# Hybrid decoder layer on eight cores: earlier issue of the last input weights, another split of the pooling read-out, a third staging buffer, meta scores in 32-column pieces

### Which function is being tuned?

```python
def hybrid_layer(h, ...):                       # D = 1024, 16 query heads, 4 KV heads of 64, window 128
    z = rms_norm(h, norm_mix_g) @ w_in          # columns: pool 1024, q 1024, k 256, v 256, two gates of 1024
    pooled = multiscale_pool(z_pool)            # causal means over 2/4/8/16 tokens, minus the token
    mixed = einsum("blgc,gcd->blgd", pooled, pool_w)
    y_pool = (mixed * pool_scale) @ w_pool_br
    y_attn = sliding_window_attention(q, k, v, sinks, rel_bias) @ w_attn_br   # 16 meta keys + 2 blocks of 128
    merged = sigmoid(z_gp) * y_pool + sigmoid(z_ga) * y_attn
    h = h + merged @ w_out
    u2 = rms_norm(h, norm_mlp_g)
    return h + square(relu(u2 @ w_up)) @ w_down
# then a final rms_norm; the 16 meta tokens are dropped
```

### What was edited?

The twelfth piece of `w_in` is issued right after the eleventh; the squares of tile 1 come after it on GpSimd, and the three bias tables no longer wait for the tenth piece. The 512 KB load into `gfin` moves behind tile 0. ScalarE reads out five pooling groups in eight and VectorE three, and two groups use other banks. The fold has three staging buffers instead of two, and its 16 groups begin two gates later and end with two per gate. Meta scores use four matmuls of 32 output rows for two of 64. The mean-squares product goes ahead of projection group z4, and one row scaling (`u2_rows`) ahead of the last attention read-out. The constants are packed more closely.

```diff
-        ((("z", 3), ("v", 0)), (("z", 4), ("r", 0))),
+        ((("z", 3), ("v", 0)), (("r", 0), ("z", 4))),
...
-P_BANK = (2, 3, 4, 1, 0, 2, 1, 3)
-P_ACT, P_DVE = (0, 3, 5, 6), (1, 2, 4, 7)
+P_BANK = (2, 3, 4, 1, 0, 2, 3, 4)
+P_ACT, P_DVE = (0, 1, 2, 5, 6), (3, 4, 7)
...
-    cbs = [sqj, HF[:, 14336:15360]]
+    cbs = [sqj, HF[:, 14336:15360], HF[:, 15360:16384]]
...
             def meta_scores(t, b, bk):
                 take(bk)
-                for p in range(2):
-                    ins = e.matmul(bank(bk)[64 * p:64 * p + 64, :], lhsT=KTm[:, p, :],
+                for kvh in range(4):
+                    p, r = divmod(kvh, 2)
+                    ins = e.matmul(bank(bk)[32 * kvh:32 * kvh + 32, :], lhsT=KTm[:, p, 32 * r:32 * r + 32],
                                    rhs=QO[:, t % 2, 4 * p:4 * p + 4, b * 128:(b + 1) * 128], start=True, stop=True,
-                                   tile_position=(0, 64 * p))
+                                   tile_position=(0, 32 * kvh))
...
                         gate_group(t + 1, c)
                         if t + 1 == nt - 1:
-                            cb_group(c, 6 + c % 2)
+                            for n in (() if c < 2 else (c - 2,) if c < 14 else (2 * c - 16, 2 * c - 15)):
+                                cb_group(n, 6 + n % 2)
...
-                if kc >= 2 and half == 0:
-                    e.wait_ge(d_cs[kc % 2], 16 * (kc // 2))
-                e.tensor_copy(out=cbs[kc % 2][:, half * 512:(half + 1) * 512], in_=bank(6 + n % 2)).then_inc(v_cb, 1)
+                if kc >= 3 and half == 0:
+                    e.wait_ge(d_cs[kc % 3], 16 * (kc // 3))
+                e.tensor_copy(out=cbs[kc % 3][:, half * 512:(half + 1) * 512], in_=bank(6 + n % 2)).then_inc(v_cb, 1)
...
             ab_gate(1, 0, 2)
+            u2_rows(0, 1)
             attn_out(nt - 1, 3)
-            u2_rows(0, 1)
...
-                if i == len(PIECES) - 1:
-                    square_sums(1)
-                    e.wait_ge(d_tc, 16)
                 e.dma_start(out=wA[:, off:off + n], in_=win_d[:, off:off + n], max_dma_last_dim=8192).then_inc(d_w[i], 16)
...
+            square_sums(1)
             e.wait_ge(d_w[len(PIECES) - 1], 16)
...
             load_x(1)
-            e.wait_ge(d_w[9], 16)
             e.dma_start(out=tabp, in_=tabp_d).then_inc(d_tp, 16)
             e.dma_start(out=tabm, in_=tabm_d).then_inc(d_tm, 16)
             e.dma_start(out=tabc, in_=tabc_d).then_inc(d_tc, 16)
-            e.dma_start(out=gfin[:], in_=pwT_d[:, 0:1024]).then_inc(d_pwf, 16)
             for t in range(nt - 1):
+                if t == 1:
+                    e.dma_start(out=gfin[:], in_=pwT_d[:, 0:1024]).then_inc(d_pwf, 16)
```

More of the change, by code:

```diff
@@ L95, in build_program @@
     tabm_d = nc.dram_tensor("tab_meta", [128, 1024], F32, kind="ExternalInput").ap()
-    cst_d = nc.dram_tensor("cst", [128, 1344], F32, kind="ExternalInput").ap()
+    cst_d = nc.dram_tensor("cst", [128, 896], F32, kind="ExternalInput").ap()
     out_d = nc.dram_tensor("out", [TOK, D], F32, kind="ExternalOutput").ap()
@@ L108, in build_program @@
     ub = A("ub", [128, 2, D], BF16)
-    cb = A("cb", [128, 1472], BF16)
+    cb = A("cb", [128, 1024], BF16)
     gfin = A("gfin_sb", [128, D], F32)
@@ L169, in build_program @@
     tabc = HF[:, 0:4096].bitcast(F32)
[L171 to L175, removed]
+    Pm = cb[:, 0:576].rearrange("p (g n) -> p g n", g=4)
+    ones = cb[:, 576:640]
+    onesm = cb[:, 640:768]
+    ident = cb[:, 768:896]
+    mean = cb[:, 896:1024]
     g_mlp = scl[:, 16:24].unsqueeze(2).broadcast_to([128, 8, 128])
@@ L222, in build_program @@
         d_ps, d_os = S("d_ps"), [S("d_os0"), S("d_os1")]
-        d_cs, d_r = [S("d_cs0"), S("d_cs1")], [S(f"d_r{i}") for i in range(4)]
+        d_cs, d_r = [S(f"d_cs{i}") for i in range(3)], [S(f"d_r{i}") for i in range(4)]
         d_ga2, d_gp2, d_p2, d_o2 = S("d_ga2"), S("d_gp2"), S("d_p2"), S("d_o2")
@@ L349, in pool_group @@
                 ins.then_inc(p_pl, 1)
-                freed[bk] = (a_pl, 4 * t + P_ACT.index(c) + 1) if c in P_ACT else (v_pl, 4 * t + P_DVE.index(c) + 1)
+                freed[bk] = (a_pl, 5 * t + P_ACT.index(c) + 1) if c in P_ACT else (v_pl, 3 * t + P_DVE.index(c) + 1)
             def gate_group(t, c):
@@ L696, in norm2 @@
                 if n == 0:
-                    e.wait_ge(d_cs[0], 64)
+                    e.wait_ge(d_cs[0], 48)
                 if n == TB:
@@ L1128, in _ @@
                     e.wait_ge(d_x[3], 16)
-                if i == len(PIECES) - 1:
-                    square_sums(1)
-                    e.wait_ge(d_tc, 16)
                 e.dma_start(out=wA[:, off:off + n], in_=win_d[:, off:off + n], max_dma_last_dim=8192).then_inc(d_w[i], 16)
                 if i == 3:
-                    e.dma_start(out=cb[:, 0:1344], in_=cst_d, max_dma_last_dim=8192).then_inc(d_cst, 16)
+                    e.dma_start(out=cb[:, 0:896], in_=cst_d, max_dma_last_dim=8192).then_inc(d_cst, 16)
+            square_sums(1)
             e.wait_ge(d_w[len(PIECES) - 1], 16)
@@ L1145, in _ @@
                 e.wait_ge(v_cb, 2 * kc + 2)
-                e.dma_start(out=comb_d[:, kc * 1024:(kc + 1) * 1024], in_=cbs[kc % 2]).then_inc(d_cs[kc % 2], 16)
+                e.dma_start(out=comb_d[:, kc * 1024:(kc + 1) * 1024], in_=cbs[kc % 3]).then_inc(d_cs[kc % 3], 16)
             e.wait_ge(p_pv, 4 * nt)
@@ L1177, in _ @@
             e.dma_start(out=tabc, in_=tabc_d).then_inc(d_tc, 16)
-            e.dma_start(out=gfin[:], in_=pwT_d[:, 0:1024]).then_inc(d_pwf, 16)
             for t in range(nt - 1):
-                e.wait_ge(v_pl, 4 * (t + 1))
-                e.wait_ge(a_pl, 4 * (t + 1))
+                if t == 1:
+                    e.dma_start(out=gfin[:], in_=pwT_d[:, 0:1024]).then_inc(d_pwf, 16)
+                e.wait_ge(v_pl, 3 * (t + 1))
+                e.wait_ge(a_pl, 5 * (t + 1))
                 e.dma_start(out=pooled_d[t], in_=PL[:]).then_inc(d_ps, 16)
@@ L1207, in _ @@
             t = nt - 1
-            e.wait_ge(v_pl, 4 * nt)
-            e.wait_ge(a_pl, 4 * nt)
+            e.wait_ge(v_pl, 3 * nt)
+            e.wait_ge(a_pl, 5 * nt)
             e.dma_start(out=pooled_d[t], in_=PL[:]).then_inc(d_ps, 16)
@@ L1223, in _ @@
             e.wait_ge(p_q, 8 * nt)
-            for i in range(2):
-                e.wait_ge(d_cs[i], 64)
+            for i, n in enumerate((3, 3, 2)):
+                e.wait_ge(d_cs[i], 16 * n)
             e.dma_start(out=slot_of("cb", 0), in_=comb_d).then_inc(d_r[1], 16)
@@ L1357, in prepare_inputs @@
     shared["gfin"] = np.asarray(norm_final_g, f).reshape(1, D)
-    cst = np.zeros((128, 1344), f)
-    cst[:, 0:128] = np.eye(128, dtype=f)
-    pm = np.zeros((128, 4, 2, 128), f)
+    cst = np.zeros((128, 896), f)
+    pm = np.zeros((128, 4, 144), f)
     tp = np.arange(128)[:, None]
-    tq = np.arange(128)[None, :]
+    tq = np.arange(144)[None, :]
     for g, wdw in enumerate((2, 4, 8, 16)):
         d = tq - tp
[L1366 to L1370, removed]
+        pm[:, g, :] = np.where((d >= 0) & (d < wdw), 1.0 / wdw, 0.0) - (d == 0)
+    cst[:, 0:576] = pm.reshape(128, 576)
+    cst[:, 576:640] = 1.0
     for kvh in range(4):
-        cst[32 * kvh:32 * kvh + 32, 1216 + 32 * kvh:1216 + 32 * kvh + 32] = 1.0
+        cst[32 * kvh:32 * kvh + 32, 640 + 32 * kvh:640 + 32 * kvh + 32] = 1.0
+    cst[:, 768:896] = np.eye(128, dtype=f)
     shared["cst"] = cst
```

### Where does the old version spend its time?

The page is one execution under the profiler, slowest core; times in us unless marked ns, Lnnn a source line. Parts: engine busy times, 40 slices in busy tenths (PEclk is TensorE's granted clock), DMA queues, the critical chain, the costliest instruction groups (busy, mean ns, idle before and its releaser), DMA issues.

```text
span 1959.2 us, 27365 instructions; the slowest of 8 cores (1945.8 to 1959.2 us)
## 1 busy us (share of the span) xinstructions
PE 1886.2 (96%) x9757; PEld 861.4 (44%) x9946; DVE 605.0 (31%) x903; ACT 613.3 (31%) x1026; POOL 438.4 (22%) x416
## 2 busy tenths in 40 slices
PE   5899999999999899999999999999999999999998
PEld 2434444444444434444444444444444444444443
DVE  4233615335153355042042142142132133113202
ACT  2445545545454433311310410410411311321221
POOL 1441232230300000601500600610510420330240
PEclk9999999999999999999999999999999999999999
DMA  9938576494762573746737646637556556563451
GB/s 175 233 75 137 108 175 116 102 177 77 176 140 66 177 245 145 262 173 214 258 129 252 220 172 215 243 144 247 201 197 215 179 208 210 205 223 135 148 196 43
DMA packets 45697, 343.51 MB, mean 175 GB/s; under 512 B 4352, under 2 KB 4352, under 8 KB 25856
## 3 DMA queue, kind: packets, MB, share of 16 engines
q1 hardware_dynamic: 36480, 306.81, 45.9%
q0 software_dynamic: 9088, 34.95, 12.9%
HBM read 322.16 MB, written 75.50 MB: 203 GB/s over the span
## 4 chain that ended last, share of the span: by engine, by line
PE 88%; DMA 6%; issue 2%; DVE 1%; ACT 1%; another core or an unknown queue 1%; SPq 0%; POOL 0%; DVEq 0%; ACTq 0%; POOLq 0%
PE ps L282 49%; PE ps L500 22%; PE ps L464 5%; PE ps L315 5%; DMA wA<-w_in 2%; PE ps L414 2%; PE ps L375 2%; DMA attn_s<-QO 1%; DMA w_comb<-HID 1%; PE ps L474 1%; DMA HID<-tab_cur 1%; PE ps L405 1%; PE ps L347 1%; PE ps L364 1%
## 5 line engine op out<-in xcount | busy, mean ns | idle before, releaser
L282 PE MATMUL ps<-UTT,wA 128*128 128x512 bf16 x3693 | 830.5, 381 | 16.4 <-DMA wA<-w_in 8.7
L282 PEld LDWEIGHTS ps<-UTT,wA 128*128 128x128 bf16 x3776 | 366.0, 98 | 468.5 <-issue 41.2
L1154 POOL TENSOR_TENSOR HID<-UTT 128x512 bf16<-128x512 f32 x256 | 280.3, 1099 | 915.9 <-ACT UTT L794 915.9
L500 PE MATMUL ps<-wA,HID 128*128 128x512 bf16 x2004 | 444.8, 379 | 2.3
L794 ACT ACTIVATE UTT<-ps 128x512 f32<-128x512 f32 x256 | 152.8, 597 | 639.4 <-PE ps L282 635.2
L500 PEld LDWEIGHTS ps<-wA,HID 128*128 128x128 bf16 x2048 | 199.2, 98 | 235.0
L315 PE MATMUL ps<-wA,UTT 128*128 128x512 bf16 x496 | 120.3, 385 | 6.8 <-DVE UTT L943 3.0
L868 DVE TENSOR_TENSOR G<-ps,G 128x512 bf16<-128x512 f32 x56 | 38.7, 691 | 283.6 <-PE ps L282 283.6
L690 ACT ACTIVATE G<-ps 128x512 bf16<-128x512 f32 x128 | 75.4, 597 | 145.8 <-PE ps L282 139.5
L464 PE MATMUL ps<-wA,QO 128*128 128x512 bf16 x500 | 112.7, 379 | 3.5 <-DVE QO L885 2.8
L282 PE MATMUL ps<-PL,wA 128*128 128x512 bf16 x502 | 112.0, 379 | 0.5
(11 more groups left out here) (112 smaller groups left out, 1236.9 us busy)
## 6 DMA issues: line engine op xcount, KB each, us to landing
wA<-w_up_bf SPq DMA_DIRECT2D x32, 2048.0 KB, 9.8
wA<-w_dn_bf SPq DMA_DIRECT2D x32, 2048.0 KB, 8.6
XZ<-xT_own SPq DMA_DIRECT2D x32, 512.0 KB, 10.6
gates_s<-G SPq DMA_DIRECT2D x16, 1024.0 KB, 10.4
wA<-w_comb SPq DMA_DIRECT2D x8, 2048.0 KB, 15.5
XZ<-x_own SPq DMA_DIRECT2D x8, 2048.0 KB, 10.5
wA<-w_out_bf SPq DMA_DIRECT2D x8, 2048.0 KB, 10.6
out<-XZ SPq DMA_DIRECT2D x32, 512.0 KB, 12.2
```

The lines of the kernel that those rows point to most:

```text
L282: ins = e.matmul(out, lhsT=lhs(kc), rhs=rhs(kc), start=(kc == 0), stop=(kc == nk - 1))
L500: ins = e.matmul(bank(bk), lhsT=HID[:, kh * 16 + kc, b * 128:(b + 1) * 128], rhs=w[:, kc, :], start=(kh == 0 and kc == 0), stop=(kh == 1 a ...
L1154: e.tensor_tensor(out=HID[:, c, :], in0=rtmp[:, c % 4, :], in1=rtmp[:, c % 4, :], op=ALU.mult).then_inc(g_sq, 1)
```

### How fast was the old version?

| what | value |
|---|---|
| median time | 1957.97 us |
| the profiled execution's own time / its span on the slowest core, core 4 | 1960.89 us / 1959.2 us |
| spans of the eight cores | 1945.8 to 1959.2 us |
| TensorE busy | 1886.2 us, 96% |
| VectorE / ScalarE / GpSimd busy | 605.0 / 613.3 / 438.4 us |
| TensorE idle in 0 to 70 us / 70 to 150 us | 22.3 / 10.5 us |
| TensorE idle in 150 to 600 us / 600 to 800 us | 13.9 / 11.2 us |
| DMA share of its 16 engines, 35 to 70 us | 1.03 |
| the largest TensorE group: 128x512 on L282 | 3693 in 830.5 us, 0.225 us each |
| a meta-score pair on L364 | 0.41 us |
| TensorE wait for VectorE's `ub` at the transposes (L474) | 1.5 us, once |
| last piece of `w_in` issued / `tab_cur` issued / that load's time | 84.10 us / 69.08 us / 14.00 us |

### Faster or slower?

Run time went down by 1.3%.

The changed kernel takes 1932.38 and 1932.40 us, the kernel before 1957.51 and 1957.97 us in the same session: a ratio of 0.9871, with a 95% interval of 0.9828 to 0.9913. (The medians over all executions, 1971.3 and 2007.86 us, hold some in which one die, that is, four of the eight cores, ran at a lower clock, and are not used.) That is 25.3 us faster. The profiled execution took 1932.38 us, 28.5 us less than the 1960.89 us of that of before; its cores lie between 1926.6 and 1930.8 us, where before they lay between 1945.8 and 1959.2.

What follows compares the result with a forecast made beforehand. TensorE, busy for 96% of the span, bounds the kernel, so only stalls and slow matmuls can be won: 8 + 8 + 1.5 + 1 = 18.5 us off 1958 gives 1939.5, rounded to 1940, between 1931 and 1950.

Steps and rivals of the forecast that it cites:

- the early issue of the last input weights: Gates of tile 0: issuing the last w_in piece with the others wins 8 us of TensorE's stall and slow matmuls.
- the pooling read-out: Pooling: its waits of 2.7 us stay, as the banks reused last hang on ScalarE's second and third copies; 0 won.
- 3 us of stall and slow clock: Gates of tile 0: left standing because DMA engines are full from 35 us and tables compete with pieces 9 to 12.
- Slow matmuls after a wait: After tile 0's gate stall, 29 matmuls take 8.51 us for 6.5; in the fold, ten take 3.78 for 2.25.
- The fold: Fold: waits of 5.2 us plus slow matmuls cost about 8 us; a third staging buffer covers them, 8 us won.
- the mean squares: TensorE's 2.4 us wait for the mean-squares read-out goes for the most part, 1.5 us won.
- The row scaling: The transposes' 1.5 us wait for the row scaling goes, 1 us won.
- the feared lateness of GpSimd's sums: Mean-squares read-out: GpSimd's sums may now come just too late, so 1.5 of the 2.4 us wait is won.
- The four narrow meta matmuls: Meta scores: four narrow matmuls run side by side as the two wide ones did, 0 us.

### Why the prediction's sum was too small

The forecast was 1940 us, 18.5 us faster; measured were 1932.4 us, 25.3 us faster, near the lower end of the given range of 1931 to 1950. Two terms of the sum failed. One is a size: the 8 us for the early issue of the last input weights, of which the stall was to leave 3 us standing, measured 11.5 us in the trace and 12.7 us in a run of that edit alone. The other is a mechanism: the pooling read-out, put at 0, gave 2.7 us. On the core that was slowest before, the two traces differ by 29.1 us, of which the terms below make up 28.1; the mean of the eight cores fell by 23.4 us.

**The main cause.** The last piece of the input weights, 1 MB as it lands, was issued at 84.10 us, behind the squares of tile 1 and the wait for a table load, and landed 15 us later; TensorE stood for 8.75 us and then ran slow matmuls. Issued with the other pieces at 21.1 us it lands at 89.3 us, just before TensorE needs it on that core, and 0.2 to 1.2 us after that on three others. With that one move and nothing else, the kernel took 1948.4 us against 1961.1 us, ratio 0.9928 (0.9913 to 0.9944), and the stretch from the first pooling group to the first scores is 31.6 us; it is 41.8 us in the trace of the kernel before, and 43.0 to 44.4 us in the three runs on the chip of the experiments that changed only the fold. It is the largest part of the measured gain.

**The piece of input weights: forecast 8, measured 11.5.** The prediction kept 3 us of stall and slow clock, because the DMA engines were full and the early bias tables would compete. That was the wrong step. TensorE waited 0 us for the last piece on that core and at most 1.2 us on any of the eight. The early tables paid: `tab_prev` landed after 31.8 us instead of 9.3, `tab_cur` after 39.4 instead of 14.0, and neither is read before the ninth gate of tile 0 is done. With the tables left late, the last piece took the same 68.2 us to land, and the kernel 1948.4 us, where it took 1948.7 us with the tables moved as well. So moving the tables brought nothing and cost nothing that these runs show. The 11.5 us are the 11.8 us of that stretch less 0.3 for the pooling read-out.

The Trainium skill, "DMA: Bandwidth & Descriptors", section "Queues, rings and completion order", says that each DMA engine takes its queues in turn, a whole packet at a time. The trace of the changed kernel agrees in so far as both queues went on at once with the engines full (share 1.00 to 1.04 between 35 and 84 us): a table issued at 47.4 us on SyncE's queue landed at 79.2 us, while the last piece, issued at 21.1 us on GpSimd's, was still under way. Packets and turns themselves are not seen there, and the tables did not make that piece land later.

**Slow matmuls after a wait.** The prediction counted these, and rightly. The windows of the kernel before on its slowest core, 4 us each from 88 us (the length, the busy times of TensorE's matmuls, its weight loads, VectorE, ScalarE and GpSimd, then granted clock, DMA share and GB/s):

```profile
88.00:92.00 4.00, 2.35 (x11) 0.87 (x9) 3.75 (x6) 4.00 (x4) 0.00 (x0) 1.00 0.94 165
92.00:96.00 4.00, 0.00 (x0) 0.00 (x0) 1.65 (x3) 3.56 (x5) 0.00 (x0) 0.79 1.02 140
96.00:100.00 4.00, 0.90 (x2) 0.38 (x4) 0.00 (x0) 0.00 (x0) 0.00 (x0) 0.50 0.98 152
100.00:104.00 4.00, 3.78 (x10) 1.38 (x10) 0.00 (x0) 0.60 (x1) 1.66 (x2) 0.50 0.96 300
104.00:108.00 4.00, 4.00 (x18) 1.72 (x17) 0.00 (x0) 1.19 (x2) 3.57 (x4) 0.93 0.30 121
```

The clock goes to 0.50, which is 1.2 GHz, while TensorE is idle, and is still there in the window in which it works again, before it comes back to 0.93. From the start of the last seven gates of tile 0 (56 matmuls) to the first scores it was 23.76 us, where the changed kernel takes 12.18: an 8.75 us wait cost about 11.6 us in all.

**The fold: forecast 8, measured 10.2 on that core, 6.1 on average.** A third staging buffer was to remove two stalls with their slow matmuls, and did: with it alone the stretch fell to 98.9 us on nearly every core, from 100.6 to 107.4 in the kernel before. What was overlooked is the new timing of the groups, worth 1.8 us more: the first group no longer waits 1.19 us for a bank still held by the attention output, and the first scores after the last group fall from 1.10 to 0.67 us. With the timing alone and two buffers, the kernel gained 3.3 us by the ratio (1957.7 us) and waits of up to 4.41 us stayed. In time the term came out as forecast: with the whole change to the fold and nothing else, two runs were 7.8 us faster than before on average. How much it is worth depends on which core is the slowest in an execution, and the 10.2 us are those of one core of one trace.

**The pooling read-out: forecast 0, measured 2.7.** This step failed in its mechanism. I counted only that the banks reused last now hang on ScalarE's second and third copies. But a copy also has to wait for its group. Before, ScalarE's second copy was of group 3, and it stood idle until TensorE had made that group. ScalarE, kernel before and then changed kernel, tile 0:

```profile
66.66 0.60 ACT L652 ACTIVATE PL<-ps 128x512 bf16<-128x512 f32 x1 [1.63 <-PE ps L347]
67.76 1.08 ACT L652 ACTIVATE PL<-ps 128x512 bf16<-128x512 f32 x2 [0.50 <-PE ps L347]
```

```profile
66.19 2.63 ACT L655 ACTIVATE PL<-ps 128x512 bf16<-128x512 f32 x5 [1.63 <-PE ps L347]
```

Reading groups 0, 1 and 2 first, it works without a gap (five copies in 2.63 us) and frees their banks sooner. TensorE's last pooling groups, before and after:

```profile
67.47 0.17 PE L343 MATMUL ps<-cb,XZ 128*128 128x16 bf16 x1
...
68.50 0.17 PE L343 MATMUL ps<-cb,XZ 128*128 128x16 bf16 x1 [0.60 <-ACT PL L652]
```

```profile
67.00 0.17 PE L343 MATMUL ps<-cb,XZ 128*128 128x16 bf16 x1
...
67.49 0.17 PE L343 MATMUL ps<-cb,XZ 128*128 128x16 bf16 x1
...
67.98 0.17 PE L343 MATMUL ps<-cb,XZ 128*128 128x16 bf16 x1
```

Group 5 to group 6 falls from 1.03 to 0.49 us, group 6 to 7 rises from 0.27 to 0.49; with the gate behind them the whole block is 0.34 us shorter in tile 0, which makes 2.7 us over 8 tiles. The same wait came once in each of the 8 tiles before, 2.7 us in all on every core, and is gone in all of them. The read-out was not changed alone in any run.

**The rest.** Putting the mean squares ahead of a projection group took its wait from 2.4 to 0.4 us (forecast 1.5 won, 2.0 measured), and the feared lateness of GpSimd's sums came once, as 1.0 us on one core. The row scaling moved ahead of the last read-out gave 1.7 us (forecast 1), the difference of the last stretch on every core. These are sizes from the traces; with 2.7 us for the read-out they come to 6.4 us, where the stretches show 6.0 on average and 7.0 on the core that was slowest before. The four narrow meta matmuls run side by side, as forecast: with them the next work begins 0.32 us after the first, with the two wide ones 0.34 us. All small parts together, with loads and fold as before, took 1952.6 us against 1960.4, ratio 0.9955 (0.9939 to 0.9972).

### What carries over to other kernels?

A load that is the last one needed belongs in the queue with its neighbours unless something must stop it; tying it to unrelated work on the issuing engine cost TensorE 8.75 us of waiting here, and slow matmuls behind it. When a bank's read-out is judged, ask when the reading engine can start on it, not only how many copies come first. Where the slowest core sets the time and a wait differs by core, removing the wait can be worth more than its mean: the fold's 6.1 us on average were 10.2 on the core that was slowest in the profiled execution, and 7.8 in the time of the runs that changed the fold alone. So read a stretch on all cores before you price it from one.

### What did the runs show of the hardware?

- A TensorE wait of 2.09 us was followed by 32 matmuls in 8.75 us, waits of 0.83 us and of 1.75 us at the same place by 32 in 7.07 us each. The two short waits cost themselves alone, the longest 1.7 us more. Behind the 2.09 us wait the granted clock was 0.57 between 92 and 96 us; behind the other two it was 1.00.
- With the DMA engines full, a 1 MB table load issued at 47.4 us on SyncE's queue beside the w_in pieces still waiting on GpSimd's landed at 79.2 us; in the kernel before it was issued at 68.7 us and landed at 78.0. The last of those pieces took as long as it did without that load beside it (68.2 us after issue). Why the one paid and the other did not was not settled here.
- The same wait for w_in varies between 7.3 and 13.9 us over the cores and runs that issued the last piece late (on one core of one of them the gap is 5.46 us and is put down to ScalarE's read-out of a gate), and is 0 to 2.1 us where it was issued early.
